# Softmax heads: the weighted sum of the block ahead placed behind the first part of the filling

### Which function is being tuned?

```python
def diff_attention(q, k, v, rel_bias, lam):
    for i in range(S // Q_BLOCK):                      # 8 blocks of 128 queries
        s = einsum(q[block i], k[:end]) * scale + bias # two maps, m = 0, 1
        s = where(rel >= 0, s, -inf)
        p = softmax(s, axis=-1)
        a = p[:, :, 0] - lam * p[:, :, 1]
        outs.append(einsum(a, v[:end]))
    return concatenate(outs)
...
proj = h @ w_in        # 3088 columns, the queries, keys, values and gates among them
```

### Which lines change?

In every block but the first of a head, the product with the values of the block ahead moves from before the first part of the filling to behind it. In the first block of a head, where the product of the last block of the head before is due, the order was so already. No instruction is added or removed.

```diff
                         a = NT * 16 + steps_before(h, b, 0)
+                        fill(a, a + STEPS[h][b][0])
                         if b:
                             weighted(h, b - 1)
-                        fill(a, a + STEPS[h][b][0])
-                        if b == 0 and h:
+                        elif h:
                             weighted(h - 1, NT - 1)
                         if h == HEADS - 1 and b == NT - 1:
                             out_first(0)
```

### What did one profiled run look like?

How to read it: one execution, slowest core, us unless ns; L and a number is a source line. 1 busy time by engine, 2 the same in 40 slices (tenths; PEclk the granted TensorE clock), 3 DMA queues, 4 the chain that set the end, 5 groups by cost and what they waited for, 6 DMA issues and landing times. The chain is left out here.

```text
span 2515.5 us, 30658 instructions
## 1 busy us (share of the span) xinstructions
PE 2430.4 (97%) x11778; PEld 1958.8 (78%) x11778; DVE 1541.4 (61%) x2509; ACT 968.1 (38%) x1763; POOL 182.8 (7%) x241
## 2 busy tenths in 40 slices
PE   6999999999999999999989999999999999999997
PEld 5788767688788888888768887777888888888876
DVE  5655576657877776546652556675686656654554
ACT  5212455544323322334553125554443333333443
POOL 1001100021000000101100011000200000001000
PEclk8999999999999999999999999999999999999998
DMA  7631300133444442565532112002322222237544
GB/s 273 226 109 34 51 26 18 38 122 93 151 151 151 154 155 93 182 237 169 179 105 67 43 34 51 26 26 67 109 83 77 91 85 76 81 135 262 184 158 136
DMA packets 220033, 283.50 MB, mean 113 GB/s; under 512 B 10719, under 2 KB 171376, under 8 KB 218864
## 3 DMA queue, kind: packets, MB, share of 16 engines
q1 hardware_dynamic: 197648, 200.77, 25.5%
q0 software_dynamic: 22240, 80.77, 9.2%
HBM read 244.00 MB, written 37.50 MB: 112 GB/s over the span
## 5 line engine op out<-in xcount | busy, mean ns | idle before, releaser
L2637 PE MATMUL ps<-hT,wsp 128*128 128x512 f32 x1440 | 333.5, 389 | 2.6 <-issue 2.6
L2637 PEld LDWEIGHTS ps<-hT,wsp 128*128 128x128 f32 x1440 | 270.0, 188 | 59.9 <-issue 4.0
L2168 PE MATMUL ps<-hT,wsp 128*128 128x512 f32 x736 | 306.0, 416 | 0.0
L2170 PE MATMUL ps<-hT,wsp 128*128 128x512 f32 x736 | 289.6, 394 | 0.0
L2169 PE MATMUL ps<-hT,wsp 128*128 128x512 f32 x736 | 288.8, 392 | 0.0
L2517 PE MATMUL ps<-wsp,asp 128*128 128x512 f32 x1080 | 254.7, 392 | 3.3 <-DVE asp L1929 3.1
L2517 PE MATMUL ps<-hT,asp 128*128 128x512 f32 x1032 | 243.6, 392 | 3.3 <-DVE asp L1929 3.2
L2517 PEld LDWEIGHTS ps<-wsp,asp 128*128 128x128 f32 x1080 | 202.2, 188 | 49.3 <-issue 4.9
L2637 PE MATMUL ps<-tsum,wasp 128*128 128x512 f32 x960 | 235.6, 403 | 0.0
L2517 PEld LDWEIGHTS ps<-hT,asp 128*128 128x128 f32 x1032 | 193.0, 188 | 48.2 <-issue 4.8
L2637 PEld LDWEIGHTS ps<-tsum,wasp 128*128 128x128 f32 x960 | 186.4, 195 | 41.4 <-DVE wasp L1988 0.4
(11 more groups left out here) (261 smaller groups left out, 3845.2 us busy)
## 6 DMA issues: line engine op xcount, KB each, us to landing
raw<-in_w_down SPq DMA_DIRECT2D x100, 512.0 KB, 3.4
F<-in_w_mod SPq DMA_DIRECT2D x80, 512.0 KB, 4.9
raw<-in_w_in SPq DMA_DIRECT2D x48, 512.0 KB, 3.8
raw<-in_w_gate_up SPq DMA_DIRECT2D x48, 512.0 KB, 4.7
F<-in_w_gate_up SPq DMA_DIRECT2D x40, 512.0 KB, 5.5
acts_d<-F POOLq DMA_DIRECT2D x38, 512.0 KB, 6.5
F<-acts_d POOLq DMA_DIRECT2D x38, 512.0 KB, 5.3
out_x<-W POOLq DMA_DIRECT2D x32, 512.0 KB, 3.4
```

The costliest lines, as they stand in the source:

```text
L2168: mm(o, a(0), b(0), start=start, stop=False)
L2170: return mm(o, a(1), b(0), start=False, stop=stop)
L2637: last = mm(bank(j, p), block_of(p, z)[:, k * P:k * P + P], times(p, zz, k), start=p < B_A22 and k == 0 and z == 0 and zz == 0, stop=k == ...
```

### What were the times without the change?

| | |
|---|---|
| time, median of 3 runs | 2517.95 us (2516.59 to 2521.08) |
| profiled execution: its time, its span | 2517.33 us, 2515.5 us |
| TensorE busy | 2430.4 us, 97% |
| VectorE busy | 1541.4 us, 61% |
| ScalarE busy | 968.1 us, 38% |
| granted TensorE clock, mean | 0.986 |
| softmax heads | about 297 to 499 us (layer 1), 1535 to 1735 us (layer 2) |
| second head of layer 1, 341 to 391 us | TensorE busy 48.04 of 50.00 us, VectorE 35.49, ScalarE 26.28 |

### What did the forecast say?

TensorE was taken to bound the softmax heads. Waits of 16 to 28 us, less half of 15.2 us and the 4.2 us, plus some 5 us for short second parts, gave about +14 us: 2532 us, range 2521 to 2546.

### Faster or slower?

Change in run time: +0.84%.

The changed kernel takes 2539.41 us (median of 4 runs, 2538.15 to 2539.99) against 2519.51 us of the kernel before on the same chip. The ratio is 1.0084, 95% interval 1.0071 to 1.0097: slower, by about 20 us. The profiled execution took 2538.15 us with a span of 2536.3 us, 20.8 us over the span before.

What follows compares the result with a forecast made beforehand.

Steps and rivals of the forecast that it cites:

- one mechanism: Softmax heads: later product's eviction stands ahead of the next block's exponentials on ScalarE, so the next scores wait; about +14 us.
- The size per place: From the fifth block's scores on: scores wait 0.4 to 0.7 us, five places in each of 8 heads, 16 to 28 us.
- half of the 15.2 us: Scores' present waits for exponentials, partly in the same places as the new waits; half of them was taken off.
- The blocks with a short second part: Blocks whose second part of the filling has one step or none: longer waits, adding some 5 us.
- the saving of 4.2 us: The product's waits for copied probabilities, 2.1 us in a layer, 4.2 us in both, would vanish.
- The strongest way to the other side: VectorE's maxima, not the eviction, hold the exponentials; shift absorbed, product's waits vanish, 2514 us; faster was given 8%.

Runs made afterwards that it cites:

- the kernel with both edits on the changed one: Changed kernel with exponentials ahead of the product's eviction on ScalarE and second transposes behind the second part of the filling: 2542.01 us, ratio 1.0104.
- the kernel before with the same edits: Kernel before, product at its old place, with exponentials ahead of the eviction and second transposes behind the second part of the filling: 2541.86 us, ratio 1.0106.

### Why was the prediction right, and which of its terms were off?

The prediction was about +14 us, by one mechanism: the product comes later, ScalarE evicts it ahead of the next exponentials, and the next scores, whose PSUM tiles are not double-buffered, wait for these. Measured: +20 us, a ratio of 1.0084. (Blocks of a head are counted from 1 here.)

**The main cause is that mechanism, and the runs show it.** The softmax heads lost 23.6 us in both layers. The product now ends one filling part later, and its eviction, first in ScalarE's order, holds back exponentials whose maxima are ready. With TensorE's new order kept and only ScalarE's order changed to exponentials first, the third and fourth block of the second head fell from 5.10 and 6.17 us to 4.82 and 5.75, their length before the change (4.80 and 5.80). With only the square of the eviction (0.28 us) taken from in front of the exponentials, the sixth and seventh block got 0.27 and 0.23 us shorter, about half and a third of their loss. With the product moved behind one step of the filling instead of two or three, the heads lost 0.9 us instead of 23.6. And with the eviction behind the exponentials everywhere, plus the second transposes put later, the third and fourth block were alike to 0.05 us with the product ahead of the filling and behind it. For the third and fourth block the cause is so shown outright; for the later ones it is shown in part, and the rest is read from the trace.

ScalarE stood idle 4.30 us for the product in the sixth block of the second head of the changed kernel, and the first maxima were ready 1.54 us before the eviction began: it did not take up the exponential in that time. The Trainium skill, on the page "PSUM — Partial Sum Buffer", section "Engine vs sequencer instructions", calls ScalarE's queue strict FIFO. The trace agrees with it by these two figures.

**The size per place.** The prediction put 0.4 to 0.7 us on the five places of a head where the next scores follow the exponentials. In the second head, the third to the seventh block, they lost 0.30, 0.37, 0.22, 0.57 and 0.71 us. For the sixth it had worked out 0.7 us, from 2.85 us between the end of the product and that of the second exponential; in the changed kernel this took 2.47 us, as the late product finds both maxima ready. The 0.22 is the place where the scores already waited 1.6 us, because the maxima were late; there the shift is mostly absorbed, as the prediction assumed for half of the 15.2 us that the scores waited for exponentials before. What is left of it comes through VectorE: the first maxima are ready 5.76 us after the block's start instead of 5.54. In the last head the fourth block lost 0.97 us in the same way: its first maxima come 1.43 us later, as VectorE waited for ScalarE's late copy of an output weight ahead of them.

**The blocks with a short second part** were put at 5 us. In the first head, the three of these five places whose block has one step there lost 1.15, 1.00 and 0.98 us, 1.6 us a layer more than the same blocks of the second head: 3.3 us in both layers.

Together the heads lost 19.3 us up to the last scores of the last head. The prediction's terms for this (16 to 28 us, less half of 15.2, plus 5) have their middle at 19.4. That they meet so closely is in part luck, as the prediction counted five such places in each head, and the last head has four and lost 1.4 us a layer there.

**The term that was wrong: the saving of 4.2 us.** The prediction let the product's waits for the copied probabilities vanish. Of these waits, 3.4 us stood where the change moves nothing: 1.25 us a layer in the last block of the last head, which has no filling at all, and 0.46 us at the product behind the heads. Only 0.38 us a layer, in the first head, vanished. And the wait in the last block, that of the last product but one, doubled (the kernel before, then the changed one, layer 1; start, us, operation, idle before and what ended it):

```profile
483.16 1.80 PE L2494 MATMUL ps<-F 128*128 128x128 f32 x14 [1.25 <-ACT F L1064]
...
495.86 2.79 PE L2494 MATMUL ps<-F 128*128 128x128 f32 x14 [2.60 <-ACT F L1064]
```

In the changed kernel ScalarE copies the probabilities later too, as that copy stands behind the same late exponentials, and in the seventh block of the last head there is no second filling and, behind it, no scores to cover it. In all, these waits rose from 4.2 to 6.1 us. With what followed at a lower clock, the stretch from the last scores of the last head to the output's first transposes grew by 1.95 and 2.39 us in the two layers, 4.3 us in place of a saving of 4.2. These 8.5 us are what lies between the middle of the prediction's sum, 15.2 us, and the 23.6 us that the heads lost; the rest of the span, 2.8 us shorter in this pair of executions, hid part of it. No run took that stretch alone.

**What was not foreseen: the clock at that place.** Behind the wait of 2.60 us the product ran at a mean granted clock of 0.61 in layer 1 and 0.54 in layer 2, and took 2.79 and 3.22 us instead of 1.80.

**What did not matter: the second transposes.** They wait for the eviction as well (4.9 us over the kernel, at 26 places), a wait that the prediction left out. With these transposes put behind the second part of the filling, so that they no longer waited, the blocks 5 to 7 kept their length to 0.02 us and the kernel stayed slow (2542.38 us): the exponentials release the scores later than that in any case.

**The strongest way to the other side** was that maxima, not the eviction, hold the exponentials, so that the shift is absorbed. It was half right: the exponentials' waits for maxima fell from 23.0 to 9.1 us a layer, so that slack was there and was used up. In most blocks it held one step of filling (0.7 us), not two or three.

### What carries over to other kernels?

A product that is moved later on the busiest engine takes its eviction with it, and with the eviction all that stands behind it in the evicting engine's order; so before moving it, read what that engine does next, and how long the busiest engine can go on without it. The slack is in the trace: the time that the next instruction waits for its other operand. A move smaller than the slack is free, and here the loss began between one step of 0.7 us and two in most blocks.

Where a wait appears at one instruction, putting that instruction elsewhere is a cheap test of whether the wait costs anything: here the second transposes' wait simply came back at the scores.

A wait that a change is to remove should be looked up in the code first: most of the 4.2 us stood at products that the change doesn't move.

### What did the runs show of the hardware?

The granted clock fell after waits of TensorE of 2.1 and 2.6 us, but not after all of those of 2.1. In the changed kernel, windows around the last head's wait (start and end, length, busy times of TensorE, its weight loads, VectorE, ScalarE and GpSimd, granted clock, DMA share, GB/s):

```profile
493.20:495.86 2.66, 0.06 (x2) 0.03 (x1) 0.00 (x0) 2.66 (x7) 0.00 (x0) 1.00 0.00 0
495.86:499.00 3.14, 3.14 (x15) 2.99 (x16) 1.79 (x5) 1.60 (x5) 0.00 (x0) 0.59 0.00 0
```

After 2.66 us with next to no work the mean clock of the next 3.14 us was 0.59, between the full 2.4 GHz and the half, 1.2 GHz. It fell, too, behind a wait of 2.13 us in the second head of the kernel with both edits on the changed one:

```profile
369.85 0.33 PE L2482 MATMUL ps<-cst,F 128*128 128x128 f32 x1 [2.13 <-ACT F L1103]
370.11 2.33 PE L2463 MATMUL ps<-F 64*128 64x512 f32 x8
```

These scores took 2.33 us, where they take 1.77 at the full clock. In this kernel the clock fell at that place in the second and third heads of both layers (scores of 2.18 to 3.05 us). In the kernel before with the same edits, the same four places wait 2.12 to 2.13 us, and the scores behind take 1.77 us at a clock of 1.00 in three of them and 3.04 us at 0.56 in one. So the drop doesn't follow from the length of the wait alone. Behind the 1.25 us that the product of the last head waited in the kernel before, the clock stayed at 1.00. The Trainium skill, on the page "TensorE: Matmul & The Clock Gate", section "Part 1: The HAM clock gate", says that the clock is halved by default and that activity releases it; what these rows show of it is that a wait on TensorE can cost again behind it, here 0.99 us behind 2.60 us.
